# The second orientation of the 32-wide inverses by exchanged operands, and fill in fewer runs

### Which function is being tuned?

```python
kk = kk / max(norm(kk), 1e-12)
# per token t, per head; state is 64x64
sa    = einsum('bhvk,bhk->bhv', state, a_t)
state = state * w_t[:, :, None, :] + sa[..., None] * b_t[:, :, None, :] + v_t[..., None] * k_t[:, :, None, :]
y_t   = einsum('bhvk,bhk->bhv', state, r_t)
...
mixed = sigmoid(gate_a) * y_da + sigmoid(gate_b) * y_rw
```

### Which lines change?

`turn_32`, which multiplied `TH32` by an identity, is gone. `grow16_turned` takes the operands of `grow16` in exchanged places, right behind it, and VectorE adds `TC16` to what it gives, where ScalarE had copied. The order of TensorE's list in a group is new: `join16` of a group stands at the end of the group before it; `carries` and `news_of_updates` stand behind fill slots 7 and 8; slots 1 and 2 stand together before `grow16`; the last pair's fill begins one slot later.

```diff
-        AFTER_LAST = 2
+        AFTER_LAST = 3
...
             def key_map(n):
-                pe.wait_ge(tok_out, 2 * n + 2)
+                if n:
+                    pe.wait_ge(turn32_out, n)
+                else:
+                    pe.wait_ge(tok_out, 2)
...
             def turn_a(n):
-                if n:
-                    pe.wait_ge(turn32_out, n)
-                else:
-                    pe.wait_ge(km_out, 1)
+                pe.wait_ge(km_out, n + 1)
...
+            def grow16_turned(n):
+                if n + 1 < GROUPS:
+                    pe.wait_ge(tok_out, 2 * (n + 1) + 2)
+                else:
+                    pe.wait_ge(carry_out, n)
+                for l, cc, h, tk in tiles_of(n):
+                    last = mm(PS[half_of(cc), FRONT + h, l * CHUNK:(l + 1) * CHUNK], joined[half_of(cc), h, l, :],
+                              TC16[half_of(cc), n % 2, l, h, :], start=True, stop=True)
+                last.then_inc(turn32_mm, 1)
...
-            def turn_32(n):
...
-                if back:
-                    join16(n)
                 fill_slot(0)
                 if own:
                     own_maps_of(n // G)
                     fill_slot(1)
-                elif front:
+                    pe.wait_ge(own_out, n // G + 1)
+                if front:
                     turn_front(ahead)
+                if not own:
+                    fill_slot(1)
+                fill_slot(2)
+                state_step(n - 1, 0)
                 if back:
                     grow16(n)
-                if own:
-                    pe.wait_ge(own_out, n // G + 1)
-                    turn_front(ahead)
-                state_step(n - 1, 0)
-                if not own:
-                    fill_slot(1)
+                    grow16_turned(n)
+                fill_slot(3)
+                state_step(n - 1, 1)
                 if back:
                     join32(n)
                 if front:
                     key_map(ahead)
-                state_step(n - 1, 1)
-                fill_slot(2)
-                if back:
-                    turn_32(n)
+                fill_slot(4)
                 state_step(n - 1, 2)
-                fill_slot(3)
                 if back:
                     grow32(n)
                 if front:
                     turn_a(ahead)
                 if maps is not None:
                     update_maps(maps, FRONT + 1)
+                fill_slot(5)
                 state_step(n - 1, 3)
-                fill_slot(4)
                 if back:
                     solve(n)
                 if front:
                     key_values(ahead, maps)
                 if back:
                     news_of_values(n)
-                fill_slot(5)
                 fill_slot(6)
                 if front:
                     beside_chain(n)
+                fill_slot(7)
+                fill_slot(8)
                 if back:
                     carries(n)
                     news_of_updates(n)
                     if n % G == G - 1:
                         own_reads(n // G)
-                fill_slot(7)
-                fill_slot(8)
+                if front:
+                    join16(ahead)
...
-                if back:
-                    act.wait_ge(turn32_mm, n + 1)
-                    a.copy(quads(TC32[:, :, :, :].rearrange("p h l n -> p h (l n)")), quads(both(FRONT, 0, P))
-                           ).then_inc(turn32_out, 1)
...
-                elif slot == 27:
+                elif slot == 26:
...
-                elif slot in (30, 33):
-                    part = (slot - 30) // 3
+                elif slot in (30, 32):
+                    part = (slot - 30) // 2
...
                     v.tensor_tensor(TH32[:, :, :, :], quads(both(CHAIN, 0, P)), TH16[:, n % 2, :, :, :],
                                     ALU.add).then_inc(t_out, 1)
+                    dve.wait_ge(turn32_mm, n + 1)
+                    v.tensor_tensor(TC32[:, :, :, :], quads(both(FRONT, 0, P)),
+                                    TC16[:, n % 2, :, :, :].rearrange("p l h n -> p h l n"),
+                                    ALU.add).then_inc(turn32_out, 1)
                 new_state(n - 1, 0)
...
                 if n >= 2:
-                    pool.wait_ge(t_out, 2 * (n - 2) + 1)
+                    pool.wait_ge(turn32_out, n - 1)
```

### Where does the old version spend its time?

How to read it: one execution, slowest core, us unless ns; L and a number is a source line. 1 busy time by engine, 2 the same in 40 slices (tenths; PEclk the granted TensorE clock), 3 DMA queues, 4 the chain that set the end, 5 groups by cost and what they waited for, 6 DMA issues and landing times. The chain is left out here.

```text
span 1162.9 us, 29742 instructions; the slowest of 8 cores (1148.9 to 1162.9 us)
## 1 busy us (share of the span) xinstructions
PE 1034.0 (89%) x11208; PEld 787.0 (68%) x11208; DVE 607.1 (52%) x977; ACT 502.9 (43%) x780; POOL 258.8 (22%) x689
## 2 busy tenths in 40 slices
PE   5999999999599999999999999986775989879995
PEld 4876787878387777767767676754554767657774
DVE  2312345455164555555555554555443567568886
ACT  3211133333263635353535353524333555547774
POOL 1000100000005455445444445554300100000000
PEclk9999999999799999999999999997887899989998
DMA  8511312120244222212121221226553768639991
GB/s 191 176 37 38 77 41 69 39 53 1 55 102 111 41 44 41 43 33 51 32 41 33 46 38 38 41 39 196 154 171 122 249 208 266 204 115 304 304 354 46
DMA packets 147785, 123.34 MB, mean 106 GB/s; under 512 B 71216, under 2 KB 120128, under 8 KB 147648
## 3 DMA queue, kind: packets, MB, share of 16 engines
q1 hardware_dynamic: 142656, 104.22, 32.0%
q10 hardware_dynamic: 2880, 10.49, 3.1%
q0 software_dynamic: 2112, 6.75, 2.4%
HBM read 114.61 MB, written 6.83 MB: 104 GB/s over the span
## 5 line engine op out<-in xcount | busy, mean ns | idle before, releaser
L253 PE MATMUL PS<-x_high,high 128*128 128x512 f32 (+2 forms) x544 | 219.3, 403 | 7.2 <-DVE low L240 7.2
L255 PE MATMUL PS<-x_high,low 128*128 128x512 f32 (+2 forms) x544 | 200.1, 368 | 0.0
L254 PE MATMUL PS<-x_low,high 128*128 128x512 f32 (+2 forms) x544 | 199.9, 367 | 0.0
L240 DVE TENSOR_TENSOR low<-raw,high 128x1024 fp32r<-128x1024 f32 x75 | 92.6, 1234 | 163.0 <-ACT high L234 162.8
L253 PEld LDWEIGHTS PS<-x_high,high 128*128 128x128 f32 x544 | 104.7, 193 | 35.4 <-issue 13.7
L234 ACT CAST high<-raw 128x1024 fp32r<-128x1024 f32 x75 | 78.7, 1049 | 112.2 <-PE PS L255 49.1
L240 DVE TENSOR_TENSOR low<-late_raw,high 128x1024 fp32r<-128x1024 f32 (+1 forms) x91 | 107.6, 1195 | 37.1 <-ACT high L234 35.3
L1855 POOL TENSOR_TENSOR substitution_term<-blocks_inverted,blocks 64x15 f32<-64x15 f32 (+7 forms) x240 | 87.3, 364 | 135.0 <-DMA blocks<-maps_out 102.5
L255 PEld LDWEIGHTS PS<-x_high,low 128*128 128x128 f32 x544 | 104.9, 193 | 17.5
L234 ACT CAST high<-late_raw 128x1024 fp32r<-128x1024 f32 (+1 forms) x91 | 92.9, 1028 | 51.0 <-PE PS L255 50.7
L254 PEld LDWEIGHTS PS<-x_low,high 128*128 128x128 f32 x544 | 105.3, 194 | 10.5 <-issue 0.5
(11 more groups left out here) (290 smaller groups left out, 1922.5 us busy)
## 6 DMA issues: line engine op xcount, KB each, us to landing
raw<-in_w_in SPq DMA_DIRECT2D x55, 512.0 KB, 4.7
late_raw<-in_w_ffn_in SPq DMA_DIRECT2D x31, 512.0 KB, 8.1
late_raw<-in_w_ffn_out SPq DMA_DIRECT2D x16, 512.0 KB, 8.4
late_raw<-in_w_ckv SPq DMA_DIRECT2D x14, 512.0 KB, 7.3
raw<-in_w_in ACTq DMA_DIRECT2D x12, 512.0 KB, 4.0
more_raw<-in_w_ffn_in SPq DMA_DIRECT2D x9, 512.0 KB, 6.9
raw<-in_xT SPq DMA_DIRECT2D x8, 512.0 KB, 9.8
maps_out<-update_maps SPq DMA_DIRECT2D x32, 128.0 KB, 4.1
```

What stands on the lines that cost most here:

```text
L240: self.nc.vector.tensor_tensor(low, self.view(self.raw, n % self.R, shape), high, ALU.subtract).then_inc(self.lo_out, 1)
L253: mm(out, left[0], right[0], start=start, stop=False)
L254: mm(out, left[0], right[1], start=False, stop=False)
L255: return mm(out, left[1], right[0], start=False, stop=stop)
```

### How fast was the old version?

| what | value |
|---|---|
| time, median of 3 | 1162.16 us (1161.63 to 1165.41) |
| span of the profiled execution, slowest core | 1162.9 us |
| busy: PE, DVE, ACT, POOL | 1034.0, 607.1, 502.9, 258.8 us |
| PE busy from 620 to 680 us | 59.11 of 60 us, granted clock 1.00 |
| DVE, ACT busy from 620 to 680 us | 32.80, 27.97 us |
| PE busy from 740 to 800 us, 860 to 890 us | 48.89 of 60, 16.72 of 30 us |
| PE waits from 400 to 740 us | 3.5 us for L1875 (POOL), 1.6 us for L1468 (ACT) |
| longest single PE wait from 740 to 895 us | 8.4 us, L1128 for L1473 (ACT) |
| L1160 to L1167, start to start | 668.23 to 668.51 us |
| L1149 to the next L253, start to start | 679.78 to 680.12 us |
| L1090 to the next L1029, start to start | 670.86 to 671.25 us |
| L1473, the ACT copy of the turned inverse | 0.37 us each, 32 times |

### What was expected?

TensorE was taken to set the pace, busy 59.11 of 60 us. Waits less savings gave +0.46 us a group, about +13 us over about 28 groups, cut to +7 for the last head: 1169 us, range 1155 to 1178.

### Did it help?

Slower: a run takes 1.2% more time than it did.

| | before | after |
|---|---|---|
| time, median (all measured executions) | 1165.41 us (1161.63 to 1188.7, 5) | 1178.18 us (1175.9 to 1193.28, 5) |
| ratio after to before | | 1.0121, 95% interval 1.0099 to 1.0143 |
| spans of the cores in the profiled execution | 1148.9 to 1162.9 us | 1161.3 to 1174.3 us |
| median of the eight core spans | 1156.1 us | 1167.4 us |

The kernel is 1.2% slower, by the ratio about 14 us. In some executions the cores of one die have a lower granted clock and take longer, and the ratios leave these out. TensorE runs 11208 matrix instructions in both kernels.

The account below looks back on a forecast made before the run.

Parts of the forecast that it names:

- Slower, and by about how much: Whole kernel: 1169 us, 1155 to 1178 in 8 of 10 cases; chances slower 0.56, same 0.18, faster 0.26.
- 13 us for the ordinary groups: All of about 28 groups: +0.46 us a group, about +13 us, before some is absorbed in the last head.
- The last pair: Last head: loads already stop TensorE, so some loss is absorbed and +7 us is taken instead of about +13.
- a wait of 8.4 us for the removed copy: Last head: a wait for ScalarE's removed copy, standing there once at 8.4 us, helps absorb some loss.
- The waits behind VectorE's extra add: State steps: VectorE makes two results, then the new state, before TensorE may go on; +0.25 us at each of two.
- at the front turn: Following front turn: needs the carries' bank, free at 1.22 us, TensorE there at 0.95; 0.27 in three groups of four, +0.2.
- The first wait: First state step: can start at 1.76 us after the small products, TensorE is there at 1.51; it waits 0.25 us.
- The sum for an ordinary group: Each group: +0.25 +0.25 +0.2 for waits, -0.14 for fill, -0.1 for small waits gone; +0.46 us.
- The saving of 0.14 for one run of fill fewer in three groups of four: TensorE's fill: one fewer run in three groups of four, each merging saving 0.19 us; -0.14 us a group.
- The other side: VectorE's steps overlap more, three waits don't appear, merged runs and shorter last stretch stay: 1155 us; chance of faster 0.26.
- the 0.19 us that joining two runs of fill was reckoned to save: TensorE's fill: a run of one unit takes 0.89 us, of two 1.59, so each merging saves 0.19 us.

### Why the prediction came out as it did

**The main cause.** The changed kernel is some 14 us slower, and 10.3 us were lost, by the profile, in one stretch of four groups, whose fill is made of the 24 products with weights loaded by DMA. There TensorE's fill was moved ahead of steps of the chain, while VectorE's and ScalarE's lists kept the splitting of the weights (cast of the high part, subtraction for the low part) behind those steps. A split then waited for a chain step that waited for the fill, and the fill waited for the split. With only those splits moved to where the fill now stands, TensorE's list untouched, that stretch fell from 116.2 to 106.1 us (105.9 before the change) and the kernel measured 1.0012 (0.9986 to 1.0039) of the kernel before, against 1.0121 for the change. The reverse shows it as well: the new fill order in those groups of the old kernel alone took that stretch to 121.0 us and the kernel to 1.0195 (1.0111 to 1.0279).

**Slower, and by about how much.** Forecast: slower, 1169 us in a range of 1155 to 1178. Measured: 1178.18 us. The direction held; the time lies just outside the range. The forecast had summed 13 us for the ordinary groups and taken off 6 for the last pair. That the 13 lie near the measured 14 is luck, as the loss was made elsewhere.

**The last pair: the step that failed.** Forecast: there some of the loss is absorbed, since loads already stop TensorE and a wait of 8.4 us for the removed copy goes, so -6 us. Measured: +10.3 us, the wrong sign. The wait for the copy did go, and in the new fill order the exchanged operands were worth some 5 us there (121.0 us with the turn by the identity, 116.2 with the exchange); in the old fill order they were worth nothing (105.9 and 107.0). The fill order cost more: TensorE's waits for low parts rose from 11.8 to 25.5 us in that stretch. The forecast looked at TensorE's list alone and asked where it would wait for a chain result; it did not ask what had stood between two fill products and, in the lists of VectorE and ScalarE, ahead of the split that the next one needs.

By the Trainium skill, "TensorE: Matmul & The Clock Gate", the table at its head, ScalarE, VectorE and GpSimd have strict first-in, first-out queues. The trace agrees: a low part whose input was ready at 822.06 us began at 827.10, behind a state that waited for TensorE.

**The waits behind VectorE's extra add.** Forecast: 0.25 us at each of two state steps and 0.27 at the front turn in three groups of four. The chain of two adds and a new state was nearly as foretold: the state step started 1.84 us after the small products, where 1.76 was the forecast. But the fill unit ahead of it took 0.94 us where an unhindered one takes 0.89, so hardly anything was waited for; at the second step it was 1.06, a wait of 0.17. At the front turn the wait was 0.17 us (0.56 against 0.39 behind the small products ahead of it) and stood in two groups of four. The first wait was over-sized because the exchanged products, taken to cost what the removed ones did, are themselves slower: the eight led to the fill after 0.61 us, where 0.34 was taken.

**The sum for an ordinary group.** Forecast: 0.24 us saved and 0.7 added, +0.46 a group, so 12 us over 26 groups. This was about three times too large. From front turn to front turn, medians over all cores and the middle pairs, the four groups of a pair took 15.1, 14.1, 16.0 and 12.9 us before and 15.2, 14.4, 15.9 and 13.2 after, about +0.15 a group or 4 us over 26. The saving of 0.14 for one run of fill fewer in three groups of four had no ground, and the fill is not in fewer runs: the change joins units 1 and 2 but parts 5 and 6, and the trace has 24 runs in four groups before and 25 after (23, if the 128x512 products of L929, which now have fill on both sides, are counted as fill). What did help was not in the sum: the fill now follows the front turn, 0.60 us after its start, where a small set followed 0.80 us after it. No run took these terms apart, so how the 0.15 us is made up is read off the rows and not shown. Over groups 1 to 27 as a whole the changed kernel took 387.2 us against 381.1. Kernels that had the old order there spread from 381.1 to 384.6 in their profiles, those with the new order from 384.9 to 387.2, so a cost of 3 or 4 us is what can be said, and single groups that stretch by 1 to 3 us now and then, in both kernels, make up part of it.

**The other side.** The forecast's way to 1155 us was that the waits don't appear and the savings stay. The waits were indeed small, but the savings were too: with the splits put in step the kernel was level with the one before, not faster. What the change saves is in this kernel about what the extra add and the slower products cost.

### What carries over to other kernels?

When work is moved in one engine's list, move its suppliers in the other engines' lists by the same number of steps. Draw for each fill product the line back to its load, and look for a step on that line that stands behind something the product itself is ahead of. Here, with two raw buffers, such a loop showed as engines that wait for each other in turn. Look at stages with different suppliers apart from each other: the same change cost about 0.15 us a group where the fill's weights were there long before, and 2.6 us a group (10.3 over four) where they came just in time.

### What did the runs show of the hardware that was not expected?

Small products with exchanged operands are not equal in cost. Eight 64x64 products of which the operands' partitions and the output's alternate over all four pairs of halves took 0.46 us (`grow16`), and the eight exchanged ones (`grow16_turned`), whose operands and output lie on the same half each time, 0.68 us; over 440 to 680 us of core 0 that is 8.4 us for 256 entries of the trace, two to a product, against 10.9 us. `turn_a`, which also keeps to the same half, took 0.65 us for its eight in the kernel before. By the Trainium skill, "TensorE: Matmul & The Clock Gate", part 3, "The mechanism", the array can be addressed in tiles that hold different weights and compute at the same time; the trace agrees in that the set on four tiles is the shorter.

A fill product that follows the 128x128 turns starts 0.02 to 0.03 us after the last turn's start (642.59 to 642.62 and 626.46 to 626.48 in the changed kernel). From the start of the six turns to the next product it was 0.60 to 0.63 us where fill follows and 0.80 where a 64x64 set does, so that place alone is worth 0.2 us, as much as the 0.19 us that joining two runs of fill was reckoned to save. Where in a group a run of fill begins matters as much as how many runs there are.
